# First attention's scores from stacked high and low parts of queries and keys

### What does this kernel compute?

```python
def chunked_attention(q, k, v, q_gain, k_gain, rel_bias):
    ...
    q = rmsnorm(q.reshape(B, S, N_HEADS, HEAD_DIM), q_gain)    # 8 heads of 64
    k = rmsnorm(k.reshape(B, S, N_HEADS, HEAD_DIM), k_gain)
    ...
        s = jnp.einsum('bqhd,bkhd->bhqk', qb, kb).astype(jnp.float32) * scale + bias
        ...
        p = jax.nn.softmax(s, axis=-1)
        return jnp.einsum('bhqk,bkhd->bqhd', p.astype(vb.dtype), vb)
```

### Which lines change?

The scores of a head become two float32r products over 128 partitions: queries with the high part in one half and the low part in the other, times keys with the high part in both halves, plus the same queries times the keys' low part over zeros. The parts of pair 0 are made before the loop, those of pairs 1 to 3 in it: ScalarE copies the queries in steps 0, 4, 8 and the keys in steps 1, 5, 9, and VectorE subtracts two steps later. GpSimd zeroes the halves of the low keys before the loop. The normalised heads are made in the order 0, 4, 1, 5, ..., so that a pair's queries and keys come together. Semaphores shared with the second attention are renamed and count on. The diff without the renamings:

```diff
+        HEAD_ORDER = (0, 4, 1, 5, 2, 6, 3, 7)
+        A_QUERY = (((2, 4), (2, 5)), ((1, 9), (1, 10)))
+        A_KEY = (((2, 6), (2, 7)), ((1, 11), (1, 15)))
+        A_KEY_LOW = (((2, 16), (2, 17)), ((2, 13), (2, 14)))
+
+        def a_query(p, c):
+
+            return d_place(A_QUERY, p % 2, c)
+
+        def a_key(p, c):
+
+            return d_place(A_KEY, p % 2, c)
+
+        def a_key_low(p, c):
+
+            return d_place(A_KEY_LOW, p % 2, c)
 ...
+            def a_query_parts(p):
+
+                act.wait_ge(qk_full_ready, 2 * p + 1)
+                if p >= 2:
+                    act.wait_ge(a_score, 8 * (p - 1))
+                for c in range(2):
+                    last = act.copy(a_query(p, c)[HOME[c], :], over[1][HOME[c], p, :])
+                last.then_inc(query_hi, 1)
+
+            def a_key_parts(p):
+
+                act.wait_ge(qk_full_ready, 2 * p + 2)
+                if p >= 2:
+                    act.wait_ge(a_score, 8 * (p - 1))
+                for c in range(2):
+                    act.copy(a_key(p, c)[HOME[c], :], over[1][HOME[c], 4 + p, :])
+                    last = act.copy(a_key(p, c)[OTHER[c], :], over[1][HOME[c], 4 + p, :])
+                last.then_inc(key_hi, 1)
+
+            a_query_parts(0)
+            a_key_parts(0)
 ...
                 if w in (5, 6, 9, 10):
                     bias_load(2 * p + q + 1)
+                if w in (0, 4, 8):
+                    a_query_parts(w // 4 + 1)
+                if w in (1, 5, 9):
+                    a_key_parts(w // 4 + 1)
                 if w >= 5 and q == 1:
 ...
+                j = HEAD_ORDER[i]
                 dve.wait_ge(h_bc, i + 1)
-                dve.scalar_tensor_tensor(over[1][:, i, :], qk_raw[:, i, :], qk_gain[:, i // 4:i // 4 + 1],
+                dve.scalar_tensor_tensor(over[1][:, j, :], qk_raw[:, j, :], qk_gain[:, j // 4:j // 4 + 1],
                                          bank[6 + i % 2][:], ALU.mult, ALU.mult).then_inc(qk_full_ready, 1)
 ...
+            def query_low_parts(p):
+
+                dve.wait_ge(query_hi, p + 1)
+                for c in range(2):
+                    last = dve.tensor_tensor(a_query(p, c)[OTHER[c], :], over[1][HOME[c], p, :],
+                                             a_query(p, c)[HOME[c], :].bitcast(F32), ALU.subtract)
+                last.then_inc(query_lo, 1)
+
+            def a_key_low_parts(p):
+
+                dve.wait_ge(key_hi, p + 1)
+                if p == 1:
+                    dve.wait_ge(qk_full_ready, 8)
+                for c in range(2):
+                    last = dve.tensor_tensor(a_key_low(p, c)[HOME[c], :], over[1][HOME[c], 4 + p, :],
+                                             a_key(p, c)[HOME[c], :].bitcast(F32), ALU.subtract)
+                last.then_inc(key_lo, 1)
+
+            query_low_parts(0)
+            a_key_low_parts(0)
             u_tile(0, bank[5])
             for w in range(2 * HEADS):
                 p, q = divmod(w, TT)
@@ -1465,6 +1530,10 @@
                     a_norm(p - 2)
                 if w == 10:
                     a_pair_lo(0)
+                if w in (2, 6, 10):
+                    query_low_parts(w // 4 + 1)
+                if w in (3, 7, 11):
+                    a_key_low_parts(w // 4 + 1)
 ...
             sum_squares("m1")
+            pool.wait_ge(sq_added, SQ["m1"] + DT)
+            pool.wait_ge(qk_full_ready, 8)
+            for p in range(2):
+                for c in range(2):
+                    if p or c:
+                        pool.wait_ge(pads_in, 2 * p + c)
+                    pool.memset(a_key_low(p, c)[OTHER[c], :].bitcast(F32), 0.0).then_inc(pads_in, 1)
+            pool.wait_ge(pads_in, 4)
 ...
-                pe.matmul(bank[6 + i % 2][:], head_select[:, P * i:P * (i + 1)], head_rows[:], start=True, stop=True).then_inc(h_bc, 1)
+                j = HEAD_ORDER[i]
+                pe.matmul(bank[6 + i % 2][:], head_select[:, P * j:P * (j + 1)], head_rows[:], start=True, stop=True).then_inc(h_bc, 1)
 ...
                 p, q = divmod(w, TT)
                 n = (q + 1) * P
+                if q == 0:
+                    pe.wait_ge(query_lo, p + 1)
+                    pe.wait_ge(key_lo, p + 1)
+                    pe.wait_ge(pads_in, min(2 * p + 2, 4))
                 for c in range(2):
                     if w >= 1:
                         pe.wait_ge(a_biased, 2 * w + c - 1)
                     if w == 0 and c == 1:
                         pe.wait_ge(acc_free, RES["u"] + 1)
-                    rows_ = slice(64 * c, 64 * c + 64)
-                    pe.matmul(bank[4 + c][:, 0:n], over[1][rows_, p, q * P:(q + 1) * P], over[1][rows_, 4 + p, 0:n],
-                              start=True, stop=True).then_inc(a_score, 1)
+                    queries = a_query(p, c)[:, q * P:(q + 1) * P]
+                    pe.matmul(bank[4 + c][:, 0:n], queries, a_key(p, c)[:, 0:n], start=True, stop=False)
+                    pe.matmul(bank[4 + c][:, 0:n], queries, a_key_low(p, c)[:, 0:n], start=False, stop=True).then_inc(a_score, 1)
 ...
```

More of the change, by code:

```diff
@@ L121 @@
 SQ, _ = numbered([("m1", 8), ("f2", 8), ("m2", 16)])
+PARTS, _ = numbered([("a", 4), ("d", 4)])
+PADS, _ = numbered([("a", 4), ("d", 8)])
 SPREAD, _ = numbered([("f1", 1), ("m1", 1), ("f2", 1), ("m2", 1)])
@@ L521, in build @@
         low_logits, f_scaled = sem("gate_low_logits_copied"), sem("gate_logits_scaled")
-        e_query_hi, e_query_lo, e_key_hi, e_key_lo, e_padded = (sem("d_" + n) for n in (
+        query_hi, query_lo, key_hi, key_lo, pads_in = (sem(n) for n in (
             "query_hi", "query_lo", "key_hi", "key_lo", "key_pads_zero"))
@@ L938, in d_query_hi @@
                     last = act.copy(d_query(h, c)[HOME[c], :], over[1][HOME[c], h, :])
-                last.then_inc(e_query_hi, 1)
+                last.then_inc(query_hi, 1)
             def d_key_hi(h):
@@ L944, in d_key_hi @@
                 if h == 2:
-                    act.wait_ge(e_key_lo, 2)
+                    act.wait_ge(key_lo, PARTS["d"] + 2)
                 if h == 3:
-                    act.wait_ge(e_query_lo, DH)
+                    act.wait_ge(query_lo, PARTS["d"] + DH)
                 for c in range(2):
@@ L950, in d_key_hi @@
                     last = act.copy(d_key(h, c)[OTHER[c], :], over[1][HOME[c], 4 + h, :])
-                last.then_inc(e_key_hi, 1)
+                last.then_inc(key_hi, 1)
             for i in range(8):
@@ L1569, in d_query_lo @@
             def d_query_lo(h):
-                dve.wait_ge(e_query_hi, h + 1)
+                dve.wait_ge(query_hi, PARTS["d"] + h + 1)
                 for c in range(2):
@@ L1574, in d_query_lo @@
                                              d_query(h, c)[HOME[c], :].bitcast(F32), ALU.subtract)
-                last.then_inc(e_query_lo, 1)
+                last.then_inc(query_lo, 1)
             def d_key_lo(h):
-                dve.wait_ge(e_key_hi, h + 1)
+                dve.wait_ge(key_hi, PARTS["d"] + h + 1)
                 if h == 2:
@@ L1582, in d_key_lo @@
                 if h == 3:
-                    dve.wait_ge(e_key_lo, 3)
+                    dve.wait_ge(key_lo, PARTS["d"] + 3)
                 for c in range(2):
@@ L1586, in d_key_lo @@
                                              d_key(h, c)[HOME[c], :].bitcast(F32), ALU.subtract)
-                last.then_inc(e_key_lo, 1)
+                last.then_inc(key_lo, 1)
             for i in range(6, 8):
@@ L1929, in _ @@
                 if h == 3:
-                    pool.wait_ge(e_key_lo, 3)
+                    pool.wait_ge(key_lo, PARTS["d"] + 3)
                 for c in range(2):
                     if h or c:
-                        pool.wait_ge(e_padded, 2 * h + c)
-                    pool.memset(d_key_low(h, c)[OTHER[c], :].bitcast(F32), 0.0).then_inc(e_padded, 1)
+                        pool.wait_ge(pads_in, PADS["d"] + 2 * h + c)
+                    pool.memset(d_key_low(h, c)[OTHER[c], :].bitcast(F32), 0.0).then_inc(pads_in, 1)
             def convolve(i):
@@ L2352, in d_scores @@
                 if q == 0 and c == 0:
-                    pe.wait_ge(e_query_lo, h + 1)
-                    pe.wait_ge(e_key_lo, h + 1)
-                    pe.wait_ge(e_padded, 2 * h + 2)
+                    pe.wait_ge(query_lo, PARTS["d"] + h + 1)
+                    pe.wait_ge(key_lo, PARTS["d"] + h + 1)
+                    pe.wait_ge(pads_in, PADS["d"] + 2 * h + 2)
                 if u >= 2:
```

### What did one profiled run look like?

The page is one execution under the profiler, slowest core; times in us unless marked ns, Lnnn a source line. Parts: engine busy times, 40 slices in busy tenths (PEclk is TensorE's granted clock), DMA queues, the critical chain, the costliest instruction groups (busy, mean ns, idle before and its releaser), DMA issues.

```text
span 1523.1 us, 18842 instructions
## 1 busy us (share of the span) xinstructions
PE 1502.9 (99%) x6934; PEld 1228.7 (81%) x6934; DVE 756.4 (50%) x1080; ACT 584.7 (38%) x951; POOL 123.7 (8%) x102
## 2 busy tenths in 40 slices
PE   8999999999999999999999999999999999999998
PEld 7888888887875688888888888887788888888886
DVE  5444432347466655444323456876657542244434
ACT  5323221224425543222212256666745443124322
POOL 0000000002005120000000024255000000000000
PEclk9999999999999999999999999999999999999999
DMA  6333353334321133333333334521233333233322
GB/s 189 97 96 97 98 138 96 97 97 128 90 83 48 56 111 97 96 96 96 97 96 97 96 98 112 183 80 40 73 118 104 97 97 97 97 97 96 97 97 97
DMA packets 247833, 151.18 MB, mean 99 GB/s; under 512 B 18128, under 2 KB 230752, under 8 KB 247520
## 3 DMA queue, kind: packets, MB, share of 16 engines
q1 hardware_dynamic: 234432, 143.67, 31.9%
q10 hardware_dynamic: 13344, 6.75, 1.7%
HBM read 144.10 MB, written 5.78 MB: 98 GB/s over the span
## 4 chain that ended last, share of the span: by engine, by line
PE 93%; DVE 3%; ACT 2%; issue 1%; DMA 1%; SPq 0%; DVEq 0%; ACTq 0%
PE bank L391 29%; PE bank L395 29%; PE bank L394 29%; DVE w_low L1213 1%; PE bank L2181 1%; PE bank L2233 1%; PE bank L2192 1%; DMA region_f<-in_x 1%; PE bank L2412 0%; ACT w_high L661 0%; PE bank L2265 0%; PE bank L2244 0%; PE bank L1980 0%; ACT region L1015 0%; PE bank L2327 0%
## 5 line engine op out<-in xcount | busy, mean ns | idle before, releaser
L391 PE MATMUL bank<-region,w_high 128*128 128x512 f32 x1484 | 581.9, 392 | 4.1 <-DVE region L1267 1.4
L395 PE MATMUL bank<-region,w_low 128*128 128x512 f32 x1484 | 576.2, 388 | 0.0
L394 PE MATMUL bank<-region,w_high 128*128 128x512 f32 x1484 | 576.0, 388 | 0.0
L1213 DVE TENSOR_TENSOR w_low<-w_raw,w_high 128x1024 fp32r<-128x1024 f32 (+1 forms) x257 | 333.6, 1304 | 143.2 <-ACT w_high L661 139.2
L661 ACT CAST w_high<-w_raw 128x1024 fp32r<-128x1024 f32 (+1 forms) x259 | 265.9, 1028 | 260.3 <-DMA w_raw<-in_ffn_w_down 101.7
L391 PEld LDWEIGHTS bank<-region,w_high 128*128 128x128 f32 x1484 | 278.8, 188 | 64.3 <-DVE w_low L1213 3.2
L395 PEld LDWEIGHTS bank<-region,w_low 128*128 128x128 f32 x1484 | 278.7, 188 | 58.2
L394 PEld LDWEIGHTS bank<-region,w_high 128*128 128x128 f32 x1484 | 278.9, 188 | 55.1
L391 PE MATMUL bank<-w_high,region 128*128 128x512 f32 x416 | 164.0, 394 | 2.4 <-ACT x L993 1.5
L395 PE MATMUL bank<-w_high,region 128*128 128x512 f32 x416 | 162.1, 390 | 0.0
L394 PE MATMUL bank<-w_low,region 128*128 128x512 f32 x416 | 162.0, 389 | 0.0
(11 more groups left out here) (279 smaller groups left out, 1209.7 us busy)
## 6 DMA issues: line engine op xcount, KB each, us to landing
w_raw<-in_ffn_w_down SPq DMA_DIRECT2D x48, 512.0 KB, 3.6
w_raw<-in_ffn_w_gate SPq DMA_DIRECT2D x44, 512.0 KB, 3.8
w_raw<-in_ffn_w_up SPq DMA_DIRECT2D x44, 512.0 KB, 3.8
w_raw<-in_w_in SPq DMA_DIRECT2D x40, 512.0 KB, 3.9
w_raw<-in_w_up SPq DMA_DIRECT2D x32, 512.0 KB, 4.0
w_raw<-in_w_down SPq DMA_DIRECT2D x32, 512.0 KB, 3.3
w_raw<-in_w_out SPq DMA_DIRECT2D x16, 512.0 KB, 3.5
region_f<-in_x SPq DMA_DIRECT2D x4, 512.0 KB, 7.3
```

The lines of the kernel that those rows point to most:

```text
L391: mm = pe.matmul(out, a_hi, b_hi, start=start, stop=False)
L394: pe.matmul(out, a_hi, b_lo, start=False, stop=False)
L395: return pe.matmul(out, a_lo, b_hi, start=False, stop=stop)
L1213: last = dve.tensor_tensor(low, piece(w_raw[b % RING]), piece(w_high[b % RING]).bitcast(F32), ALU.subtract)
```

### How long did it take before?

| | |
|---|---|
| median of 3 (lowest to highest) | 1525.7 us (1525.48 to 1526.44) |
| profiled execution: time, span | 1525.04 us, 1523.1 us |
| TensorE busy over the span | 1502.9 us (99%) |
| VectorE, ScalarE busy over the span | 756.4 us (50%), 584.7 us (38%) |
| 465 to 475 us: TensorE, VectorE, ScalarE | 10.00, 6.52, 6.24 us |
| 475 to 485 us: the same | 10.00, 5.52, 6.59 us |
| 485 to 495 us: the same | 10.00, 7.36, 5.08 us |
| 495 to 505 us: the same | 10.00, 7.00, 6.92 us |

### What was expected?

The prediction took TensorE to set the pace in the first attention's loop, with VectorE and ScalarE close behind. About 12 us of delays less a 1.5 us gain meant about 10 us lost: 1536 us, range 1528 to 1543.

### What happened to the run time?

| | before | after |
|---|---|---|
| median | 1525.65 us | 1542.39 us |
| lowest to highest | 1525.48 to 1526.44 | 1541.44 to 1542.76 |
| span of the profiled execution | 1523.1 us | 1539.7 us |

What follows compares the result with a forecast made beforehand.

Steps and rivals of the forecast that it cites:

- the engine that sets the pace: First attention's loop, about 456 to 505 us: TensorE has no visible idle time; VectorE and ScalarE follow it closely.
- the gain of the new products: TensorE's scores in the first attention's loop: 0.1 to 0.15 us per step, estimated 1.5 us over 16 steps.
- the idle 40% of VectorE and ScalarE: First attention's loop, 49 us: both about 60% busy, but the added 8.2 and 11.1 us don't fall into gaps.
- the rival: First attention's loop: idle 40% of both engines absorbs the copies, only TensorE's 1.5 us counts, 1524.2 us; no separate chance given.
- the four key copies of the loop's second step (step 1): ScalarE, 2.5 us ahead of the weight copy of 461.33: step 1 alone should cost about 2 us.
- the delays from making the parts of three pairs: First attention's loop: each of three makings delays TensorE by 2 to 6 us, together about 12 us.
- The path it gave: Step 1: key copies delay the weight copy, then VectorE's low part, step 2's minimum and step 3's scores; about 2 us.
- Its sum: Whole kernel: about 12 us of TensorE delay less the 1.5 us gain, about 10 us lost, giving 1536 us.
- The forecast loss: Whole kernel: about 10 us net, nothing given back afterwards because TensorE is full; chance of slower 0.83.

### Why was the prediction right, and what was missing in it?

The main cause of the 16.7 us: the high and low parts of the later three pairs of heads are made inside a loop that TensorE fills completely, by operations that stand in ScalarE's and VectorE's order ahead of work on which TensorE's next scores and transposes depend, or that are themselves what the next scores wait for. With the new products and all of TensorE's waits kept, but the copies and subtractions cut from 512 to 8 columns, the kernel took 1526.86 us instead of 1542.39 us. With the making left out altogether it took 1523.43 us. With the parts made but the old products used, and no wait of TensorE for the parts, it still took 1539.32 us.

1. The prediction took TensorE as the engine that sets the pace, and counted only what makes it wait. That held: its idle time in the loop rose from 0.5 to 12.6 us.

2. It put the gain of the new products at 1.5 us, from the spacing of such products in the second attention. Measured by themselves they saved 2.0 us (ratio 0.9985, 0.9975 to 0.9994).

3. It did not count the idle 40% of VectorE and ScalarE as room for the new work. Right: the rival, in which the gaps take the work in, gave 1524.2 us. Both engines are still idle for over a third of the stretch after the change (49.2 and 50.1 us busy in 78.3 us), and TensorE waits all the same.

4. It said that the four key copies of the loop's second step (step 1), ahead of a weight copy, would cost 2 us at the scores of step 3. These start 2.4 us later. With all the copies moved to the end of their steps, behind the weight copy, the pooled copy and the copy of the spread sums, the wait before these scores went from 3.10 to 0.17 us and the whole kernel from 1542.39 to 1536.18 us. So the place, not the 11.1 us of copies as such, made 6.2 us of the loss.

5. It put the delays from making the parts of three pairs at 2 to 6 us each, about 12 us together. TensorE's idle time, against the kernel that makes none of them, grew by 11.6 us. The path it gave explains only about half of that, though. It had the minimum, and so the scores, stand behind the new work: 5.1 us of the idle time ended with a minimum. Another 6.1 us ended with the subtraction that gives the low keys, because it stands at the end of the step just before the scores that read it; the prediction did not name this wait. It also gave most of its words to ScalarE. With copies or subtractions alone at full width the losses were 7.5 and 8.4 us: VectorE counts as much.

6. The term that was missing is the clock. The prediction priced every product at full clock, but with the waits that it forecast the granted clock fell to half (1.2 GHz) three times, for 12.3 us of busy time. The same products took 6.6 us more busy time than in the kernel without the making. Its sum, 12 us lost and 1.5 us gained, gave 1536 us; with 6.6 us more it would have been 1542.6 us, and 1542.39 was measured. The forecast loss, 10 us, was thus well short of the 16.7 us, and it was partly luck that the range was wide enough: its upper end of 1543 us was 0.6 us away.

Still open: how much of the loss is TensorE's direct wait for the low keys. The old products without that wait took 3.1 us less than the whole change, although the products themselves cost 2.0 us more; but that kernel's runs scatter by 7 us, and without the wait other waits take its place. No run moved the subtractions to an earlier step, as the copies were moved within theirs, and none made all the parts before the loop.

### What carries over to other kernels?

In a loop where one engine is always busy and the others feed it in order, price an added operation by what stands behind it in its engine's order, not by that engine's idle share: the same copies at the end of their step instead of ahead of the weight copy were worth 6.2 us. Look also at how far ahead of its reader an operand is made: low keys subtracted in the step just before their scores held TensorE up for 2.08 and 4.05 us. If the sum of waits so found has gaps of several us of TensorE, add the clock: here 11.6 us of added idle time brought 6.6 us of slower work with it. A cheaper product worth 2.0 us does not pay for 30 operations of 0.6 to 0.7 us made in such a loop.

### What was unexpected of the hardware?

In a stretch in which TensorE was still busy for 65.7 of 78.3 us the granted clock fell to half three times, twice shortly behind a wait of it (3.10 and 2.08 us) and once within one (4.05 us), and the work that followed ran at half speed. I had counted a wait by its length alone. The length does not tell by itself which wait brings a fall. The 1.96 us wait of the same kernel brought none, nor did waits of 1.95 and 2.37 us with whole copies alone, while with whole subtractions alone one of 1.86 us was followed by a fall and one of 1.85 us was not. In the kernels whose waits in the loop were all below 1 us (before, with 8 columns, without the making) the clock stayed at 1.00 there.

Cutting an operation from 512 to 8 columns does not make it free: 196 of 620 ns remain on ScalarE and 162 of 686 ns on VectorE. The kernel with the 30 operations so cut, and TensorE's waits for them, took 3.4 us more than the one without either (1526.86 beside 1523.43 us).
